# Hybrid retention and sliding-window attention layer on 8 cores: the first stage taken tile by tile of the model dimension

**Trace summary.** One profiled execution on the slowest core, in us unless ns is written; L12 is line 12 of the kernel. 1 busy time (PEld: TensorE's weight loads), 2 busy tenths in 40 slices (PEclk: granted clock), 3 DMA queues, 4 the chain that ended last, 5 costly groups with the idle time before them and its releaser, 6 DMA issues.

```text
span 292.1 us, 4820 instructions; the slowest of 8 cores (289.7 to 292.1 us)
## 1 busy us (share of the span) xinstructions
PE 281.6 (96%) x1411; PEld 237.3 (81%) x1411; DVE 195.9 (67%) x393; ACT 142.1 (49%) x291; POOL 13.3 (5%) x25
## 2 busy tenths in 40 slices
PE   6899999999999999999999999999999999999992
PEld 5888888888888888787888888888888898789881
DVE  0697595899988678768378368547746944728553
ACT  2595598978454445445356057136315524333030
POOL 0000200000000100001001001000100000001100
PEclk9799999999999999999999999999999999999997
DMA  5999976973997643334123223211205014544503
GB/s 151 297 317 315 338 256 156 321 246 128 270 293 210 141 146 110 89 108 157 53 68 112 102 72 110 108 37 39 69 3 146 0 29 185 156 137 142 76 12 132
DMA packets 14968, 42.62 MB, mean 146 GB/s; under 512 B 1888, under 2 KB 2016, under 8 KB 14944
## 3 DMA queue, kind: packets, MB, share of 16 engines
q1 hardware_dynamic: 14800, 42.32, 47.1%
q10 hardware_dynamic: 144, 0.00, 0.0%
HBM read 41.27 MB, written 1.05 MB: 145 GB/s over the span
## 4 chain that ended last, share of the span: by engine, by line
PE 92%; DMA 4%; DVE 1%; ACT 1%; issue 0%; SPq 0%; DVEq 0%; POOLq 0%; ACTq 0%
PE proj L801 40%; PE proj L677 26%; PE proj L904 8%; PE ps_state L740 4%; PE proj L700 4%; DMA biased<-first 4%; PE proj L847 3%; PE ps_pair L700 1%; PE ps_pair L817 1%; PE ps_turn L724 1%; PE ps_pair L821 1%; PE ps_pair L881 1%; PE ps_pair L884 1%; PE ps_turn L859 1%; PE ps_turn L834 1%; PE ps_state L700 1%
## 5 line engine op out<-in xcount | busy, mean ns | idle before, releaser
L801 PE MATMUL proj<-w_sb,x_sb 128*128 128x512 f32 x504 | 120.2, 394 | 0.4 <-ACT tok L1118 0.3
L801 PEld LDWEIGHTS proj<-w_sb,x_sb 128*128 128x128 f32 x504 | 93.1, 188 | 19.9 <-issue 1.0
L677 PE MATMUL proj<-w_sb,x_sb 128*128 128x512 f32 x336 | 78.6, 392 | 0.0
L677 PEld LDWEIGHTS proj<-w_sb,x_sb 128*128 128x128 f32 x336 | 62.5, 188 | 12.8
L1094 ACT CAST x_sb<-stage 128x512 fp32r<-128x512 f32 x30 | 18.1, 623 | 38.7 <-DVE stage L1396 37.7
L1425 DVE TENSOR_TENSOR x_sb<-stage,x_sb 128x512 fp32r<-128x512 f32 x30 | 20.1, 685 | 17.9 <-ACT x_sb L1094 17.8
L656 POOL TENSOR_TENSOR rs<-zs,minus_half 128x1 f32<-128x1 f32 x16 | 9.9, 626 | 194.3 <-DVE zs L1360 194.3
L1011 ACT ACTIVATE stage<-stage 128x1024 f32<-128x1024 f32 x14 | 14.9, 1065 | 4.1 <-DMA stage<-x_rows 4.1
L1396 DVE TENSOR_TENSOR stage<-stage,proj 128x512 f32<-128x512 f32 x12 | 8.2, 682 | 11.2 <-PE proj L765 11.2
L740 PEld LDWEIGHTS ps_state<-kv_sb 128*128 128x128 f32 x112 | 13.7, 191 | 0.6
L1425 DVE TENSOR_TENSOR x_sb<-s_sb,x_sb 128x512 fp32r<-128x512 f32 x12 | 8.3, 692 | 8.8 <-ACT x_sb L1094 8.2
(11 more groups left out here) (187 smaller groups left out, 365.7 us busy)
## 6 DMA issues: line engine op xcount, KB each, us to landing
stage<-x_rows SPq DMA_DIRECT2D x17, 512.0 KB, 5.2
stage<-x_turned SPq DMA_DIRECT2D x24, 256.0 KB, 2.8
stage<-w_blocks SPq DMA_DIRECT2D x8, 512.0 KB, 7.0
kv_sb<-w_blocks SPq DMA_DIRECT2D x7, 512.0 KB, 8.7
stage<-w_out_att SPq DMA_DIRECT2D x4, 512.0 KB, 4.3
stage<-w_out_ret SPq DMA_DIRECT2D x4, 512.0 KB, 3.8
biased<-w_pairs SPq DMA_DIRECT2D x3, 512.0 KB, 7.9
stage<-first SPq DMA_DIRECT2D x2, 512.0 KB, 9.3
```

The costliest lines, as they stand in the source:

```text
L677: mm = nc.tensor.matmul(bank[:, 0:width], rows(xp, k), w_part(b, wp, k), start=(first and k == ks[0] and xp + wp == 0), stop=(last and k = ...
L801: mm = nc.tensor.matmul(bank[:, :], left(g, xp)[:, k, :], w_sb[:, RIGHT_SLOT[p], wp, k, :], start=(p in ("P1", "P5", "P2") and k == 0 and ...
```

**Starting point.**

| what | value |
|---|---|
| time, median of 3 runs | 294.39 us (294.33 to 295.23) |
| the profiled execution's own time | 293.93 us |
| its span, slowest core (core 0) | 292.1 us (cores: 289.7 to 292.1) |
| TensorE matmul busy | 281.6 us, 96% |
| TensorE weight load busy (overlaps) | 237.3 us, 81% |
| VectorE busy | 195.9 us, 67% |
| ScalarE busy | 142.1 us, 49% |
| moved by DMA | 42.62 MB, mean 146 GB/s |
| chain that ended last | TensorE 92%, DMA 4% |

**Reference program.**

```python
h = rms_norm(x, g_pre)
proj = jnp.einsum('bsd,dc->bsc', h, w_in)          # w_in: 1024 x 3328
rq, rk, rv, rg, aq, ak, av, ag = jnp.split(proj, bounds, axis=-1)
#  512 512 512 512 512 128 128 512 columns
ret = retention(rq, rk, rv) * jax.nn.silu(rg)       # 4 heads, chunks of 128, a state carried on
att = swa_sink_attention(aq, ak, av, sinks) * jax.nn.silu(ag)   # window 128, 8 query / 2 kv heads
out = jnp.einsum('bsc,cd->bsd', jnp.concatenate([ret, att], -1), w_out)
x = x + rms_norm(out, g_post)
```

**Change tried.** Before, the first stage loads four pieces of 512 KB ("f": two tiles of the akav weights and of the two own chunks' turned rows), then four of 512 KB with the aq weights ("w", 0), each with rows of 4 KB, with the previous chunk ("x", 2) between; TensorE takes keys and values in groups of two tiles, and the queries after them. After, each of the eight tiles has an input of its own, loaded in two halves of 256 KB with rows of 2 KB: "f" holds 256 columns of akav weights and 256 of own rows, "g" the 512 columns of aq weights. The steps of a tile are x (rows of both chunks, 256 wide), a (akav weights, 256 wide) and q (aq weights, 512 wide); the previous chunk's two steps p come last. ScalarE waits for the gain at the first weight step and no longer ahead of all steps. TensorE does for each tile akav and then aq of both own chunks, and keys and values of the previous chunk at the end. The buffers of the early pieces and the steps that free them for later pieces change with it.

```diff
@@ -57,9 +57,10 @@
 RV, RK = BLOCKS.index("rv"), BLOCKS.index("rk")
 
 
+
 AKAV = BLOCKS.index("akav")
-UNITS = [(AKAV, t) for t in range(OWN + 1)]
-UNITS += [(b, t) for b in range(len(BLOCKS)) if b != AKAV for t in range(OWN)]
+UNITS = [(AKAV, 0), (AKAV, 1), (0, 0), (0, 1), (AKAV, 2)]
+UNITS += [(b, t) for b in range(2, len(BLOCKS)) for t in range(OWN)]
 OWN_UNITS = len(UNITS)
 BANKED = [u for u in UNITS if u[0] != AKAV]
 
@@ -116,32 +117,16 @@
 
 
 
-FIRST_STEPS = []
-EARLY_LOADS = []
-
-
-def first_steps(piece, *steps):
-    EARLY_LOADS.append(piece)
-    FIRST_STEPS.extend((piece, ks) for ks in steps)
-
-
-def first_tile_steps(i):
-    return (2 * i,), (2 * i + 1,), (2 * i, 2 * i + 1)
-
-
-first_steps(("f", 0), *first_tile_steps(0))
-first_steps(("f", 1), *first_tile_steps(1))
-first_steps(("x", 2), (0, 1, 2, 3))
-first_steps(("f", 2), *first_tile_steps(2))
-FIRST_STEPS.append((("x", 2), (4, 5, 6, 7)))
-first_steps(("f", 3), *first_tile_steps(3))
-for _p in range(4):
-    first_steps(("w", 0, _p), (2 * _p,), (2 * _p + 1,))
-EARLY_LOADS += ["ident", ("w", 2, 0), ("w", 2, 1)]
-
-
-AKAV_TURNS = [(0, (0, 1)), (1, (0, 1)), (0, (2, 3)), (1, (2, 3)), (2, (0, 1, 2, 3)), (0, (4, 5)), (1, (4, 5)),
-              (2, (4, 5)), (0, (6, 7)), (1, (6, 7)), (2, (6, 7))]
+EARLY_LOADS = [(_part, _k) for _k in range(KT) for _part in ("f", "g")] + [("x", 2), "ident", ("w", 2, 0), ("w", 2, 1)]
+
+
+
+FIRST_STEPS = [(_kind, _k) for _k in range(KT) for _kind in ("x", "a", "q")] + [("p", 0), ("p", 1)]
+
+
+def first_done(kind, k):
+    return FIRST_STEPS.index((kind, k)) + 1
+
 
 WARM_UPS = 10
 
@@ -223,10 +208,11 @@
         def by_head(ap):
             return ap.rearrange("p (h n) -> p h n", n=P)
 
-        early_home = {("f", 0): flat(v_own[:, :, :]), ("f", 1): stage[:, 0, :], ("f", 2): flat(biased[:, :, :]),
-                      ("f", 3): stage[:, 1, :], ("x", 2): stage[:, 2, :],
-                      ("w", 0, 0): flat(tok[:, :, :]), ("w", 0, 1): flat(q_t[:, :, :]),
-                      ("w", 0, 2): flat(k_t[:, :, :]), ("w", 0, 3): flat(kv_sb[:, 0, :, :]),
+        tile_home = [flat(v_own[:, :, :]), flat(biased[:, :, :]), stage[:, 0, :], stage[:, 1, :], flat(q_t[:, :, :]),
+                     flat(k_t[:, :, :]), stage[:, 2, :], flat(tok[:, :, :])]
+        early_home = {("f", k): home[:, 0:SEC] for k, home in enumerate(tile_home)}
+        early_home |= {("g", k): home[:, SEC:DM] for k, home in enumerate(tile_home)}
+        early_home |= {("x", 2): flat(kv_sb[:, 0, :, :]),
                       ("w", 2, 0): flat(gates[:, 0, :, :]), ("w", 2, 1): flat(gates[:, 1, :, :])}
 
         k_sb, v_sb = kv_sb[:, 0, :, :], kv_sb[:, 1, :, :]
@@ -411,30 +397,21 @@
 
 
         def first_step(i):
-            piece, ks = FIRST_STEPS[i]
-            raw, k0, half = early_home[piece], ks[0], ks[0] // HALF_KT
-            if piece[0] == "w":
-                parts, raw = [w_part(0, part, k0) for part in range(2)], w_raw(raw, k0)
-            elif piece[0] == "x":
-                parts = [prev_late(part) if half else x_sb[:, 4, part, :, :] for part in range(2)]
-                raw = by_head(raw[:, SEC * half:SEC * (half + 1)])
-            elif len(ks) == 1:
-                parts = [w_part(AKAV, part, k0) for part in range(2)]
-                raw = raw[:, 2 * P * (k0 % 2):2 * P * (k0 % 2 + 1)]
+            kind, k = FIRST_STEPS[i]
+            if kind == "p":
+                piece, raw = ("x", 2), by_head(early_home["x", 2][:, SEC * k:SEC * (k + 1)])
+                parts = [prev_late(part) if k else x_sb[:, 4, part, :, :] for part in range(2)]
+            elif kind == "q":
+                piece = ("g", k)
+                parts, raw = [w_part(0, part, k) for part in range(2)], early_home[piece]
+            elif kind == "a":
+                piece = ("f", k)
+                parts, raw = [w_part(AKAV, part, k) for part in range(2)], early_home[piece][:, 0:2 * P]
             else:
-                at = k0 % HALF_KT
-                parts = [x_sb[:, half:2 * OWN:2, part, at:at + 2, :] for part in range(2)]
-                raw = raw[:, SEC:DM].rearrange("p (t k n) -> p t k n", t=OWN, n=P)
+                piece, half = ("f", k), k // HALF_KT
+                parts = [x_sb[:, half:2 * OWN:2, part, k % HALF_KT, :] for part in range(2)]
+                raw = early_home[piece][:, 2 * P:SEC].rearrange("p (t n) -> p t n", n=P)
             return parts[0], parts[1], raw, early_in[EARLY_LOADS.index(piece)]
-
-
-        def row_step(t, k):
-            if t == OWN:
-                return FIRST_STEPS.index((("x", 2), (0, 1, 2, 3) if k < HALF_KT else (4, 5, 6, 7)))
-            return FIRST_STEPS.index((("f", k // 2), (k - k % 2, k - k % 2 + 1)))
-
-        def weight_step(b, k):
-            return FIRST_STEPS.index((("f", k // 2) if b == AKAV else ("w", b, k // 2), (k,)))
 
         def released(n):
             piece = PIECES[n]
...
@@ -517,7 +494,10 @@
                     sp.dma_start(early_home[piece].rearrange("p (h c) -> p h c", h=2),
                                  turned_rows(piece[1])).then_inc(early_in[i], 16)
                 else:
-                    raw = first[piece[1], :, :] if piece[0] == "f" else source(piece)
+                    if piece[0] == "w":
+                        raw = source(piece)
+                    else:
+                        raw = first[piece[1], ("f", "g").index(piece[0]), :, :]
                     sp.dma_start(early_home[piece], raw).then_inc(early_in[i], 16)
 
             def load(n):
...
@@ -527,10 +507,9 @@
                 elif HOME[n] == 3:
                     sp.wait_ge(warmed, 1)
                 else:
-                    kept = {0: (("f", 1), (2, 3)), 1: (("f", 3), (6, 7)), 2: (("x", 2), (4, 5, 6, 7)),
-                            4: (("w", 0, 3), (7,)), 5: (("w", 0, 1), (3,)), 6: (("w", 0, 2), (5,)),
-                            7: (("f", 0), (0, 1)), 8: (("f", 2), (4, 5))}[HOME[n]]
-                    sp.wait_ge(first_lo, FIRST_STEPS.index(kept) + 1)
+                    kept = {0: ("q", 2), 1: ("q", 3), 2: ("q", 6), 4: ("p", 1), 5: ("q", 4), 6: ("q", 5), 7: ("q", 0),
+                            8: ("q", 1)}[HOME[n]]
+                    sp.wait_ge(first_lo, first_done(*kept))
                 home = piece_home(n)
                 if PIECES[n][0] == "x":
                     sp.dma_start(home.rearrange("p (h c) -> p h c", h=2),
@@ -691,24 +670,25 @@
                 mm.then_inc(unit_done, 1)
 
             def first_tile(b, t, k):
-                x_step, w_step = row_step(t, k), weight_step(b, k)
+                w_made = first_done("a" if b == AKAV else "q", k)
+                x_made = first_done("p", k // HALF_KT) if t == OWN else first_done("x", k)
                 rows = prev_part if t == OWN else partial(x_part, t)
                 width = 2 * P if b == AKAV else SEC
                 for xp, wp in passes:
-                    pe.wait_ge(*((first_hi, max(x_step, w_step) + 1) if xp + wp == 0 else
-                                 (first_lo, (w_step if wp else x_step) + 1)))
+                    pe.wait_ge(*((first_hi, max(x_made, w_made)) if xp + wp == 0 else
+                                 (first_lo, w_made if wp else x_made)))
                     mm = nc.tensor.matmul(own_bank(b, t)[:, 0:width], rows(xp, k), w_part(b, wp, k),
                                           start=(k == 0 and xp + wp == 0), stop=(k == KT - 1 and xp == 1))
                 if k == KT - 1:
                     mm.then_inc(unit_done, 1)
 
             def first_units():
-                for t, ks in AKAV_TURNS:
-                    for k in ks:
-                        first_tile(AKAV, t, k)
                 for k in range(KT):
-                    for t in range(OWN):
-                        first_tile(0, t, k)
+                    for b in (AKAV, 0):
+                        for t in range(OWN):
+                            first_tile(b, t, k)
+                for k in range(KT):
+                    first_tile(AKAV, OWN, k)
 
             def turn(n):
                 kind, t = TURNS[n]
@@ -1153,10 +1133,11 @@
 
             def first_high(i):
                 hi, _, raw, loaded = first_step(i)
-                _, ks = FIRST_STEPS[i]
+                kind, k = FIRST_STEPS[i]
                 act.wait_ge(loaded, 16)
-                if len(ks) == 1:
-                    nc.scalar.activation(hi, raw, ACT.Copy, scale=gain[:, ks[0]:ks[0] + 1]).then_inc(first_hi, 1)
+                if kind in ("a", "q"):
+                    act.wait_ge(gain_in, 16)
+                    nc.scalar.activation(hi, raw, ACT.Copy, scale=gain[:, k:k + 1]).then_inc(first_hi, 1)
                 else:
                     nc.scalar.copy(hi, raw).then_inc(first_hi, 1)
 
@@ -1164,7 +1145,6 @@
 
             act.wait_ge(half_made, 1)
             nc.scalar.copy(first_act[:, :], minus_half[:, 0:1])
-            act.wait_ge(gain_in, 16)
             for i in range(len(FIRST_STEPS)):
                 first_high(i)
             w_high(2, 0)
```

(26 more changed lines are left out.)

**Predicted.** TensorE was taken to bound the kernel: start 7.15 + 19.1 of matmuls + about 4.0 of slow clock and waits ends the first stage at 30.2 us, 1.2 less; minus 0.2 of later waits, 1.0 us gained: 293.4 us, range 291.9 to 294.9.

**Effect.** The edit hardly moved the run time (-0.44%).

The kernel after takes 292.53 us against 293.92 us, medians of 12 runs each; ratio 0.9956, 95% interval 0.9941 to 0.9971. The ratio leaves out one run of the kernel after, of 331.63 us, in which the cores of one half of the chip showed a lower clock; by the ratio the kernel after takes 1.3 us less, by the medians 1.4. In the profiled execution the slowest core took 290.6 us (core 2), before 292.1 (core 0); the cores lie between 288.8 and 290.6, where they lay between 289.7 and 292.1.

What follows compares the result with a forecast made beforehand.

Steps and rivals of the forecast that it cites:

- the start would move: First stage: rows go first without the gain, then one part of about 0.46 us; TensorE starts near 7.15, 1.1 us earlier.
- about 4.0 us of slow clock and early waits would stay: First stage: about 4.0 us of slow clock and early waits remain after the change, against 4.1 us before.
- 19.1 us of matmuls at the full rate: First stage: 72 matmuls of 256 columns take 8.2 us and 48 of 512 take 10.9 us, together 19.1.
- loads keep up from the first tile on: First stage: a tile's 512 KB take 1.8 us at 296 GB/s against 2.1 us of matmuls, so loads should stay ahead.
- The late piece that held ScalarE of core 0 until 13.35: First stage: the late arrival at 13.35 should cost nothing after the change.
- The 16.7 us of matmuls over eight tiles: First stage: full-rate matmuls of 16.7 us over eight tiles, giving 2.1 us for each tile.
- The way to the other side: First tiles: 2 KB rows and sixteen issues deliver later, TensorE idles and stays at low clock longer; 295.4 us; slower 0.19.
- nothing later would take back more than 0.2 us: Behind the first stage: only small waits, put at 0.2 us, take back some of the gain.
- 1.2 us at the end of the stage: End of the first stage: 7.15 + 19.1 + about 4.0 = 30.2 us, 1.2 less than before.

**Why the prediction was right in the time and wrong in two of its terms.**

**The main cause of the outcome.** The first stage ends 3.2 us earlier in the mean of the cores (ag begins at 27.01 instead of 30.23), for two reasons. TensorE starts 2.15 us earlier (5.58 instead of 7.73), with no idle time between warm-up and first matmul, and the stage then takes 1.1 us less (21.4 instead of 22.5), as 2.1 us of matmuls stand against each 512 KB that comes and the slow stretch behind the start is gone. Of this 1.9 us is lost again before the second group of transposes, 1.4 of it in visible waits, nearly all for the splits of the next block's weights (called ag), and 1.3 us are left in the time (292.53 against 293.92, ratio 0.9956 with an interval of 0.9941 to 0.9971).

**The tile order brings part alone, the halves only with it.** With the new order but whole 512 KB tiles the stage ended 1.2 us earlier than before, and the ratio was 0.9976 (0.9958 to 0.9995). With the early loads in halves but the old order it ended 0.6 us later, ratio 1.0012 (0.9993 to 1.0032): the start came 0.9 us earlier, but five cores then idled 1.06 to 2.47 us for the second piece. Both together: 3.2 us. The old order needs both halves for its first step. In the new one the first 256 KB hold rows and key and value weights, enough to begin.

**That the start would move: right, but mis-sized.** The prediction put the first matmul at 7.15 instead of 8.24, on core 0. It came at 5.47 there. The prediction had kept the landing of the gain (the norm's weights g_pre, which scale the first weights) at 6.68 and taken out only the work of ScalarE behind it. But the gain, 4 KB, itself came earlier: 4.1 to 5.9 us after its issue in the kernel before, 2.8 to 3.4 us in the kernel after, 3.9 to 6.3 us again with whole tiles in the new order, and 3.2 to 4.3 us with halves in the old one. So the size of the loads beside it set most of that. The new start is bounded in the main by the warm-up: with four warm-up matmuls instead of ten the first real one came at 5.05 instead of 5.58 in the mean. The Trainium skill, "DMA: Bandwidth & Descriptors", section "Queues, rings and completion order", says that each DMA engine takes turns between the queues that have work, a packet at a time; the traces agree as far as the shorter rows beside the gain go with its earlier landing, but single packets were not looked at.

**That about 4.0 us of slow clock and early waits would stay: wrong.** The prediction added up a start, 19.1 us of matmuls at the full rate and 4.0 us carried over from core 0 of the kernel before. The stage takes 27.01 - 5.58 = 21.4 us, 2.3 more than the 19.1 us (in the kernel before 22.5, 3.4 more, in the mean). Before, core 0 idled for 2.26 us after its warm-up and then ran at a granted clock of 0.50 from 10 to 12 us, and over 8 to 15 at 0.76. After, the granted clock of all eight cores is 1.00 from 6 to 15, and the rate bears it out: the six matmuls of 512 columns of the first tile take 1.53 to 1.59 us on every core. Most of what is left is the second tile: on core 2 its 2.1 us of matmuls stretch from 8.61 to 11.84, after 0.38 us of idle time. The Trainium skill, "TensorE: Matmul & The Clock Gate", section "What's actually happening", says that the slow level is the default and that activity lifts it; the traces agree: a warm-up of four ran at the slow rate throughout (8 records in 2.05 us), and after it and 1.90 us of idle time the first tile took 2.00 + 2.76 us on core 0, where behind a warm-up of ten and no idle time it took 1.13 + 1.53 on core 2.

**How much of the gain was clock.** Less than the slow rows suggest. Taking the warm-up short in the kernel after made the stage 1.0 us longer, moved its end by 0.5 us (it began 0.5 us earlier) and the ratio to 0.9971 (0.9949 to 0.9992), which overlaps that of the kernel after. Six more warm-up matmuls in the kernel before left one core of eight at the slow clock and gave 0.9987 (0.9968 to 1.0007), the stage ending 0.2 us earlier. A faster TensorE then waits for the next tile.

**That loads keep up from the first tile on: nearly right.** At 318 GB/s a tile takes 1.65 us against 2.1 us of matmuls. On core 2 TensorE idles for 0.9 us in all between 8 and 11 us, in pieces of 0.38 us and less, and from 11 us on it is busy throughout the stage. The late piece that held ScalarE of core 0 until 13.35 costs nothing any more. (The 16.7 us of matmuls over eight tiles would be 16.4 by the prediction's own rates, which changes nothing.) The way to the other side that the prediction named, more and smaller loads that bring the first tiles later, showed with the old order, where halves made the second piece's split begin 0.9 us later, and not in the kernel after.

**That nothing later would take back more than 0.2 us: wrong, and as large a miss as the start and the stage.** The weights of the next block had been ready in time only because the stage was long: their last piece landed at 28.5 to 30.6 us in the kernel before and at 28.2 to 29.8 in the kernel after, hardly sooner. Now TensorE came 3.2 us earlier and waited, 0.8 to 2.4 us by core. Two things hold the last piece. On core 2 it had landed at 28.2 (issued at 13.99, 14.2 us), but ScalarE, in order, stood behind a step that waited until 29.41 for the norm's factor, and split it from 29.99 on; TensorE went on at 32.98. On cores 4 and 5 it landed only at 29.8. With its split moved ahead of that step and the loads left, the piece landed at 29.2 to 30.0 and ScalarE waited for it instead (0.47 to 1.18 us on six cores), the split began 0.1 us earlier in the mean, and the ratio was 0.9977 (0.9958 to 0.9996). With the piece also loaded ahead of the rows for the norm, all bytes kept, it was split from 27.7 on in the mean, and the waits fell from 1.40 to 0.35 us. The time still did not fall (0.9984, 0.9966 to 1.0002): two cores lost their clock in the first tiles, two others waited 1.25 us at about 123 us for ScalarE to read a bank. Whether such an order can bring the rest of the gain stays open, and so does why the early waits differ from core to core.

**The sum.** The prediction had 1.2 us at the end of the stage and 0.2 us of loss, 1.0 us in all. Measured were 3.2 us and 1.9 us, and 1.3 us in the time. Both terms were too small by 1.7 to 2.0 us, and it is luck that they cancel. The 293.4 us also set out from 294.39, the median of 3 runs; the 12 runs of the kernel before gave 293.92, which is 0.5 of the 0.9 us between 293.4 and 292.53.

**What to carry to other kernels.**

At the start of a kernel, ask what the first matmul truly needs, and load exactly that first; cutting a load in halves brought nothing as long as the first step waited for both. A stage that is made shorter meets the deadlines of the next one: list when the next block's operands are ready, not only when they land, before counting the gain. Look at the order of the loads as well as at in-order engines where a step that waits for something slow stands ahead of a split that TensorE needs: moving the step alone only showed the load behind it.

**What the runs showed of the hardware beyond what was expected.**

- A load of 4 KB (the gain, issued by ScalarE's queue) took 4.1 to 5.9 us to land beside loads of 512 KB with 4 KB rows, and 2.8 to 3.4 us beside loads of 256 KB with 2 KB rows, issued at the same moment. Over all profiled kernels it was 3.7 to 6.6 us beside the large loads (24 cores) and 2.7 to 4.3 us beside the small ones (40 cores).
- Twice the number of loads in halves did not slow the stream: over 8 to 15 us the cores moved 305 GB/s in the mean before (291 to 324) and 318 after (309 to 327); halves with the old order moved 301.
- Cores of the kernel before that show a granted clock of 1.00 still ran at about half rate. Core 2 took 5.76 us for 24 matmuls of 256 columns, 0.240 us each, and core 4 took 5.62 us for 23, where 44 took 5.00 us later on core 4, 0.114 us each. The warm-up took 4.61 us on core 2 and likewise on cores 1, 4 and 5, and all four show 1.00 throughout; the four that show 0.50 are those whose warm-up took 3.91 to 4.52 us.

```profile
1.47 4.61 PE L913 MATMUL ps_state<-kv_sb 128*128 128x128 f32 x20 [1.47 <-DVE kv_sb L1598]
...
8.19 5.76 PE L700 MATMUL ps_pair<-w_sb,x_sb 128*128 128x256 f32 x24 [2.12 <-ACT x_sb L1161]
```

- The rate of matmuls is the safer sign of the clock. The Trainium skill, "TensorE: Matmul & The Clock Gate", section "Seeing it yourself", warns that the trace's records of the clock have been seen to be unreliable; this trace agrees.
- In the kernel before with 16 warm-up matmuls core 4 fell to a granted clock of 0.50 after 1.63 us of idle time, while cores 0, 2 and 7 kept 1.00 and the rate after 1.00, 1.46 and 2.14 us (22 matmuls in 3.34, 3.33 and 3.05 us). The idle time alone does not tell which core falls.
